# Root factor of three norms behind their products, splits in the residual, low parts of the down products on GpSimd, modulation sums at other places

## The chip, the cores and the metric

The kernel runs on one core of one Trainium2 chip. The time is the device time of one execution in microseconds (us). Five engines work beside each other: TensorE (PE; its weight loads are the row PEld), VectorE (DVE), ScalarE (ACT), GpSimd (POOL), and SyncE (SP), which only issues transfers. They meet at semaphores alone, and each runs its own instructions in the written order.

## The reference

256 tokens of width 1024 go through three layers, all in float32: a state-space mixer (Mamba2) with a convolutional feed-forward block, a differential attention with the same kind of block, and a layer with sparse attention, a linear recurrence and a third block whose norms are modulated by a vector c. What matters here:

```
rms_norm(x, g) = x * rsqrt(mean(x*x, features) + eps) * g

x = x + mamba2(x)                       # ends in the product "so"
x = x + conv_ffn(x)                     # norm n1, up0, depthwise conv, silu(gate)*up, dn0
k, v = rms_norm(x, kv_ln) @ kv_w        # norm n2, two gains on one x
q    = rms_norm(x, attn_ln) @ q_w       # q and k are normed again per head
x = x + diff_attention(q, k, v)         # ends in the product "ao"
x = x + conv_ffn(x)                     # norm n3, up1, dn1
mod = silu(c) @ w_ada + b_ada           # 6 x 1024 numbers
xn  = rms_norm(x, g_mix) * (1 + sc1) + sh1      # norm n4; qb, kk, kiv, qi, gates
x = x + ga1 * (merged @ w_out)
x = x + ga2 * conv_ffn(rms_norm(x, g_ffn) * (1 + sc2) + sh2)   # n5, up2, dn2
out = rms_norm(x, g_final)              # n6
```

## The kernel before

Activations lie with features on partitions: x is 8 tiles (m = 0 to 7) of 128 features by 256 tokens. Every weight matrix comes in slabs of 1 MB (128 x 2048 numbers), 178 of them, in a ring of three. Float32 products are made from two halves: ACT copies a slab from `raw` into the rounded high part `wh` (L392), DVE subtracts it and leaves the low part `wl` (L399), and PE runs three products for each pair of tiles, `wl*xh`, `wh*xl`, `wh*xh` (L628), 48 to a slab. Activations are split in the same way (`xh` by ACT L1075, `xl` by DVE L1468). On DVE `lo(name, s)` splits the slab two places ahead (LEAD = 2) of slab s of the stream `name`; on ACT `hi(name, s)` does.

The order of the work is written out by hand, engine by engine. A stage that ends in the residual works like this: DVE adds the finished tile m to x (L1493, in the dn stages L1519), ACT squares it (L1057), DVE adds up the squares (L1453). Then comes the norm, on the path from one stage to the next: PE sums the squares over the features (L719, L723), ACT takes the root (L1063), DVE the reciprocal (L1459), PE spreads it over the partitions (L733), DVE multiplies x by gain and factor (L1474), ACT and DVE split the result, and PE starts the next stage as the eight tiles come. Where PE would idle there, it multiplies into a bank that nobody reads (L704, `keep_busy`).

In an up stage each of 22 slabs gives a gate and an up tile. ACT reads a tile from its bank with the last tap and the bias (L1225), DVE adds two more taps from the same bank (L1586, four instructions a slab), ACT takes the silu (L1216), DVE multiplies (L1746), ACT makes the high part `hh` (L1221) and DVE the low part `hl` (L1753) for the down product.

The modulation product is no matmul: `w_ada` comes as 96 pieces of 256 KB through GpSimd's queue into a ring of two (L605), and DVE multiplies and sums each with silu(c) in one instruction (L1440, followed by a short read of the sum). A table gives how many slabs of a stream carry two of these, one ahead of the DVE half of the slab's split and one behind it. The next piece is fetched only when one has been used:

```
ADA = {z..: 1 each, "so": 5, "dn0": 10, k, v, q: 1 each, "ao": 3, "dn1": 10}   # slabs
def lo(name, s):
    ada(name, s)
    split_lo(dve, PL.S[name] + s + LEAD)
    ada(name, s)
def residual(...):
    for s in range(n):
        if s < n - 1:
            lo(name, s)
        ... add tile, give the bank back, accumulate squares
```

## Time and profile before

| what | value |
|---|---|
| median of 3 runs | 1320.35 us (1316.74 to 1323.26) |
| profiled execution | 1323.19 us, span 1321.1 us |
| PE, PEld, DVE, ACT busy | 93%, 90%, 71%, 55% of the span |
| POOL busy | 56.7 us, 96 of its instructions issue `w_ada` |
| granted TensorE clock, mean | 0.97 |
| `keep_busy` products | 250 of about 0.4 us |

The program has no loop over the whole: each stage stands once in the span, so a stage is read from its own stretch. The stretches are: z 107 to 212 us, so to 265, up0 to 398, dn0 to 462, attention to 614, ao to 636, up1 to 770, dn1 to 834, then the third layer. Matmuls overlap, so PE's busy time says little; what counts is where its next product waits, and for whom. In a row of the chain the columns are start, length and piece; in a timeline they are start, length, engine, line, operation, result<-operands, and in brackets the idle time before and its releaser.

### The profile page before, as it was taken

To read this page: it belongs to the slowest core of one execution; us is meant where nothing else is said; L and a number is where in the kernel's file an instruction comes from. 1 tells how busy PE (TensorE), PEld (TensorE's weight loads), DVE (VectorE), ACT (ScalarE), POOL (GpSimd) and SP (SyncE) were. 2 spreads that over 40 slices of the span, in tenths; PEclk is the share of its full clock that TensorE was granted. 3 is DMA by queue.
4 is the path that set the end of the run, shared out by engine and by line. 5 is a ranking of instruction groups with operands and counts; after the bars stand their busy time and mean duration, and the time that the engine had idled before them with its cause. 6 is when DMAs were issued, how large, how long until landed. Compare 5 with 4: busy or idle time off the path is not lost.

```text
span 1321.1 us, 24735 instructions
## 1 busy us (share of the span) xinstructions
PE 1230.6 (93%) x9546; PEld 1184.6 (90%) x9546; DVE 934.0 (71%) x1686; ACT 723.3 (55%) x1073; POOL 56.7 (4%) x115
## 2 busy tenths in 40 slices
PE   6998888999999988888999999899889899999997
PEld 5998787899999988878999999899878799999997
DVE  4977987688877677665887866549755576887743
ACT  4765665365664355554666542546874436666631
POOL 1000000100001101100000001000000000000000
PEclk9899998999999999989999999899999999999999
DMA  6545453655556745522455457443322343555450
GB/s 251 179 158 173 143 204 113 230 181 173 188 183 234 257 168 189 182 97 75 167 189 188 176 207 261 171 160 108 127 85 96 128 160 128 196 186 191 151 199 32
DMA packets 38417, 220.75 MB, mean 167 GB/s; under 512 B 4943, under 2 KB 7488, under 8 KB 16960
## 3 DMA queue, kind: packets, MB, share of 16 engines
q1 hardware_dynamic: 27504, 189.97, 40.9%
q0 software_dynamic: 8112, 26.75, 5.8%
q10 hardware_dynamic: 2720, 2.90, 0.7%
q8 instruction: 57, 0.93, 0.3%
q14 instruction: 24, 0.20, 0.0%
HBM read 218.49 MB, written 1.11 MB: 166 GB/s over the span
## 4 chain that ended last, share of the span: by engine, by line
PE 62%; DVE 18%; ACT 10%; DMA 6%; issue 3%; DVEq 0%; POOL 0%; ACTq 0%
PE ps L628 56%; DMA ada_w<-in_w_ada 6%; DVE wl L399 4%; ACT wh L392 3%; DVE ada_w L1440 1%; DVE work L1474 1%; DVE xl L1468 1%; PE ps_idle L704 1%; DVE small L1819 1%; PE ps L817 1%; DVE work L1701 1%; DVE work L1813 1%; DVE work L1615 1%; DVE work L1646 1%; DVE work L1950 1%
## 5 line engine op out<-in xcount | busy, mean ns | idle before, releaser
L628 PE MATMUL ps<-xh,wl 128*128 128x256 f32 x1784 | 515.3, 289 | 13.2 <-DVE wl L399 9.8
L628 PE MATMUL ps<-xl,wh 128*128 128x256 f32 x1784 | 509.7, 286 | 0.0
L628 PE MATMUL ps<-xh,wh 128*128 128x256 f32 x1784 | 509.5, 286 | 0.0
L399 DVE TENSOR_TENSOR wl<-raw,wh 128x2048 fp32r<-128x2048 f32 (+1 forms) x178 | 400.9, 2254 | 133.9 <-ACT wh L392 133.9
L628 PEld LDWEIGHTS ps<-xh,wl 128*128 128x128 f32 x1784 | 347.8, 195 | 20.5 <-DVE wl L399 11.1
L392 ACT ACTIVATE wh<-raw 128x2048 fp32r<-128x2048 f32 (+1 forms) x178 | 333.7, 1878 | 57.5 <-PE ps L628 48.4
L628 PEld LDWEIGHTS ps<-xl,wh 128*128 128x128 f32 x1784 | 347.7, 195 | 0.5 <-issue 0.2
L628 PEld LDWEIGHTS ps<-xh,wh 128*128 128x128 f32 x1784 | 347.4, 195 | 0.0
L628 PE MATMUL ps<-actr,wh 128*128 128x256 f32 x1888 | 341.1, 283 | 0.0
L628 PEld LDWEIGHTS ps<-actr,wh 128*128 128x128 f32 x1888 | 295.0, 192 | 0.1
L628 PE MATMUL ps<-actr,wl 128*128 128x256 f32 x944 | 269.2, 285 | 7.2 <-DVE wl L399 4.7
L628 PEld LDWEIGHTS ps<-actr,wl 128*128 128x128 f32 x944 | 181.5, 192 | 10.0 <-DVE wl L399 5.9
L1586 DVE SCALAR_TENSOR_TENSOR work<-ps,vecs,work 128x255 f32<-128x255 f32 (+1 forms) x336 | 144.5, 476 | 50.7 <-ACT work L1225 41.7
L1225 ACT ACTIVATE work<-ps,vecs 128x256 f32<-128x256 f32 x132 | 74.2, 564 | 140.6 <-PE ps L628 140.3
L1057 ACT ACTIVATE work<-x 128x256 f32<-128x256 f32 x56 | 22.4, 418 | 137.0 <-DVE x L1519 42.9
L1440 DVE CUSTOM_DVE_ANT_0 ada_w<-ada_w,cact 128x512 f32<-128x512 f32 x96 | 65.2, 686 | 43.6 <-DMA ada_w<-in_w_ada 43.3
L605 POOL DMA_DIRECT2D ada_w<-in_w_ada x96 | 51.9, 541 | 748.5 <-DVE ada_sum L1440 747.6
L704 PE MATMUL ps_idle<-tri,ident 128*128 128x256 f32 x250 | 64.1, 399 | 0.0
L704 PEld LDWEIGHTS ps_idle<-tri,ident 128*128 128x128 f32 x250 | 47.0, 199 | 6.8 <-issue 1.5
L1258 ACT ACTIVATE work<-work,small 128x128 f32<-128x128 f32 (+1 forms) x48 | 21.5, 450 | 31.0 <-DVE small L1819 31.0
L1216 ACT ACTIVATE work<-work 128x256 f32<-128x256 f32 x66 | 26.6, 403 | 3.6 <-DVE work L1586 3.6
L1753 DVE TENSOR_TENSOR actr<-work,actr 128x256 f32 (+1 forms) x66 | 27.6, 419 | 0.5 <-ACT actr L1221 0.2
(252 smaller groups left out, 1045.5 us busy)
## 6 DMA issues: line engine op xcount, KB each, us to landing
raw<-in_up SPq DMA_DIRECT2D x66, 1024.0 KB, 4.9
ada_w<-in_w_ada POOLq DMA_DIRECT2D x96, 256.0 KB, 4.3
raw<-in_xbc SPq DMA_DIRECT2D x12, 1024.0 KB, 5.1
raw<-in_z SPq DMA_DIRECT2D x8, 1024.0 KB, 6.7
raw<-in_so SPq DMA_DIRECT2D x8, 1024.0 KB, 6.7
raw<-in_dn0a SPq DMA_DIRECT2D x8, 1024.0 KB, 5.5
raw<-in_dn1a SPq DMA_DIRECT2D x8, 1024.0 KB, 5.4
raw<-in_dn2a SPq DMA_DIRECT2D x8, 1024.0 KB, 4.9
```

The lines of the kernel that those rows point to most:

```text
L392: nc.scalar.activation(wh[:, b % RING, 0:n], raw[:, b % RING, 0:n], ACT.Copy).then_inc(hi_done, 1)
L399: nc.vector.tensor_tensor(wl[:, b % RING, 0:n], raw[:, b % RING, 0:n], wh[:, b % RING, 0:n].bitcast(F32), ALU.subtract).then_inc(lo_done, 1)
L605: pool.dma_start(ada_w[:, a % ARING, :], io["w_ada"][a // 2][:, 512 * (a % 2):512 * (a % 2) + 512])\
L628: mm = nc.tensor.matmul(o, l, r, start=start and n == 0, stop=stop and n == 2)
L704: nc.tensor.matmul(ps_idle[:, 0:T], ident[:, :], tri[:, 0:2, :].rearrange("p a b -> p (a b)"), start=True, stop=True)
L1057: A(sq[:, m % 2, :], x[:, m, :], ACT.Square).then_inc(sq_done, 1)
L1216: A(gsil[:, (j - 1) % RING, :], pre[:, 2 * ((j - 1) % RING), :], ACT.Silu)\
L1225: A(pre[:, 2 * (j % RING) + t, :], bank(tile_group(up, j, t))[:, 0:T], ACT.Identity, scale=vdyn(f"up_w{f}", 88 + 2 * s + t), bias=vdyn(f"u ...
L1258: A(lg[:, cols], lg[:, cols], ACT.Exp, scale=-1.0, bias=mins[:, q, row + i:row + i + 1], accum_out=sums_[:, row + i:row + i + 1]).then_inc ...
L1440: V.tensor_tensor_reduce(out=w, in0=w, in1=cact[:, 512 * half:512 * half + 512], scale=1.0, scalar=0.0, op0=ALU.mult, op1=ALU.add, accum_o ...
L1586: return V.scalar_tensor_tensor(dst[:, d:T], src[:, 0:T - d], w, dst[:, d:T], ALU.mult, ALU.add)
L1753: V.tensor_tensor(dst, hbuf[:, (j - 2) % RING, :], src.bitcast(F32), ALU.subtract)\
```

## The change

- **Root factor.** For n1, n2 and n3 the products of the next stage take x times gain, without the factor. The gain and the split of each tile m come right after its residual add: ACT copies with the gain as scale, DVE makes the low part in one instruction (`gained_low`). The last slab of these residuals now runs `hi` and `lo` too. PE sums the squares after the first tile of the first slab and spreads the reciprocal after its second; DVE copies the spread factor into `rstd`, and multiplies each tile by it as it leaves its bank (two instructions more for each slab of up0 and up1, k and q). The taps then read that copy. v takes the factor as a scale in its ACT copy. The gain of q goes into that of k. The seven `keep_busy` products of each of the three norms are gone.
- **Second input of n2.** `x2h`, `x2l` for q are made after the last tile of dn0, eight copies on ACT and eight instructions on DVE.
- **Low parts.** `hl` of all three blocks is made by GpSimd (`hidden_low`), which therefore issues the pieces of `w_ada` in four stretches, between these loops.
- **Modulation sums.** They leave z, k, q and v; so, ao, dn0 and dn1 now carry two on every slab, qb, kk, kiv, qi, woa and wor get the rest. The first half of `mod` is added up before n4, the second before the residual of wout.

```
-ADA = {**{f"z{half}{gr}": 1 for gr in range(4) for half in "ab"}, "so": 5, "dn0": 10,
-       **{f"{w}{s}": 1 for w in "kv" for s in range(4)}, "q0": 1, "q1": 1, "q2": 1, "q3": 1, "ao": 3, "dn1": 10}
+ADA = {"so": 8, "dn0": 12, "ao": 4, "dn1": 12, "qb": 2, "kk": 1, "kiv": 1, "qi": 2, "woa": 2, "wor": 4}
 assert sum(ADA.values()) == 48
+DEFERRED = {"n1": (1, "ffn_ln0"), "n2": (2, "kv_ln"), "n3": (4, "ffn_ln1")}
+XN_USES = {0: 0, 5: 1, 6: 2, 7: 3}
...
-            for a in range(96):
-                if a >= ARING:
-                    pool.wait_ge(ada_used, a - ARING + 1)
-                pool.dma_start(ada_w[:, a % ARING, :], io["w_ada"][a // 2][:, 512 * (a % 2):512 * (a % 2) + 512])\
-                    .then_inc(ada_in[a % ARING], 16)
...
+            def modulation_weights(first, last):
+                for a in range(first, last):
+                    if a >= ARING:
+                        pool.wait_ge(ada_used, a - ARING + 1)
+                    pool.dma_start(ada_w[:, a % ARING, :],
+                                   io["w_ada"][a // 2][:, 512 * (a % 2):512 * (a % 2) + 512])\
+                        .then_inc(ada_in[a % ARING], 16)
+            def hidden_low(f):
+                def stage(i, j):
+                    s = RING * i + j
+                    pool.wait_ge(hh_done, NF * f + s + 1)
+                    dst = hl[:, bass.ds(s, 1), :] if not isinstance(i, int) else hl[:, s, :]
+                    src = hh[:, bass.ds(s, 1), :] if not isinstance(i, int) else hh[:, s, :]
+                    nc.gpsimd.tensor_tensor(dst, hbuf[:, j % RING, :], src.bitcast(F32), ALU.subtract)\
+                        .then_inc(low_done, 1)
+                repeat(pool, NF, stage)
+            modulation_weights(0, 16 + ARING)
+            hidden_low(0)
+            modulation_weights(16 + ARING, 48 + ARING)
+            hidden_low(1)
+            modulation_weights(48 + ARING, 72 + ARING)
...
+            modulation_weights(72 + ARING, 96)
+            hidden_low(2)
...
+                    if deferred and isinstance(i, int) and i == 0 and j == 0:
+                        for t in range(2):
+                            acquire(pe, g0 + t)
+                            for k in range(kts):
+                                if t == 0:
+                                    ready(k)
+                                off = k * width + t * P
+                                mm = mm3(bank(g0 + t)[:, 0:T], (wh[:, r, off:off + P], wl[:, r, off:off + P]),
+                                         (X[0][:, k, :], X[1][:, k, :]), k == 0, k == kts - 1, False)
+                            mm.then_inc(half_done if t == 0 else slab_done, 1)
+                            (norm_squares if t == 0 else norm_factor)(*deferred)
+                        return
...
+            def norm_squares(name, r):
+                g = PL.G[name]
+                acquire(pe, g)
+                acquire(pe, g + 1)
+                sum_of_two([bank(g), bank(g + 1)], r).then_inc(misc_done, 1)
+            def norm_factor(name, r):
+                pe.wait_ge(rstd_done, r + 1)
+                over_features(bank(PL.G[name] + 1), rinv_t).then_inc(misc_done, 1)
...
-                norm_sum(norm, r)
-                stream(f"up{f}", (xh, xl), x_ready(use))
+                if norm in DEFERRED:
+                    stream(f"up{f}", (xh, xl), x_ready(use), deferred=(norm, r))
+                else:
+                    norm_sum(norm, r)
+                    stream(f"up{f}", (xh, xl), x_ready(use))
                 stream(f"dn{f}", (hh, hl), lambda k: pe.wait_ge(low_done, LOW0 + NF * f + k + 1))
             ffn(0, "n1", 1, 1)
-            norm_sum("n2", 2)
...
-                    if s < n - 1:
+                    if to or s < n - 1:
                         hi(name, s)
                     for m, g in last_of(s):
+                        if to:
+                            given_back(act, g)
+                            A(xh[:, m, :], x[:, m, :], ACT.Copy, scale=vec(DEFERRED[to][1], m)).then_inc(xh_done, 1)
                         square(r, m, g)
...
+                        if norm_name in DEFERRED:
+                            act.wait_ge(conv_step, taps0 + 4 * s - 1)
+                        else:
+                            given_back(act, tile_group(up, j - 1, 0), i)
...
+                            if norm_name in DEFERRED:
+                                given_back(act, tile_group(up, j, t), i)
+                                src = scaled[:, 2 * (j % RING) + t, :]
+                            else:
+                                wait_tile(act, up, i, j, t)
+                                src = bank(tile_group(up, j, t))[:, 0:T]
...
+            ffn(0, "n1", [], {}, 1, None, "n2")
+            for m in range(KD):
+                A(x2h[:, m, :], x[:, m, :], ACT.Copy, scale=vec("attn_ln", m)).then_inc(xh_done, 1)
+            norm("n2", [])
...
+                    given_back(act, g)
...
-                    A(squares(what, m), bank(g)[:, 0:T], ACT.Square).then_inc(kq2_done, 1)
...
+                    A(squares(what, m), dst[:, m, :], ACT.Square).then_inc(kq2_done, 1)
...
+            def gained_low(use, gain, m, h_, l_):
+                dve.wait_ge(xh_done, 8 * use + m + 1)
+                V.scalar_tensor_tensor(l_[:, m, :], x[:, m, :], vec(gain, m), h_[:, m, :].bitcast(F32),
+                                       ALU.mult, ALU.subtract).then_inc(xl_done, 1)
+            def tile_added(r, m, to):
+                if to and m == 7:
+                    gained_low(*DEFERRED[to], m, xh, xl)
+                if m:
+                    accumulate(r, m - 1)
+                if to and m < 7:
+                    gained_low(*DEFERRED[to], m, xh, xl)
+            def norm_factor(name):
+                g = PL.G[name] + 1
+                given_back(dve, g - 1)
+                V.reciprocal(rinv_t, rms_t).then_inc(rstd_done, 1)
+                wait_misc(dve, name, 1)
+                give_back(V.tensor_copy(rstd, bank(g)[:, 0:T]), g)
+                given_back(dve, g)
+            def residual(name, r, n, tiles, scale=None, to=None):
                 for s in range(n):
-                    if s < n - 1:
+                    if to or s < n - 1:
                         lo(name, s)
...
-                        if m:
-                            accumulate(r, m - 1)
+                        tile_added(r, m, to)
...
-                norm(*norm_args)
+            residual("so", 1, 8, lambda s: [(s, PL.G["so"] + s, 0, 1)], to="n1")
+            def ffn(f, norm_args, r, scale=None, to=None):
+                deferred = norm_args[0] in DEFERRED
+                if deferred:
+                    norm_factor(norm_args[0])
+                else:
+                    norm(*norm_args)
...
+                    if deferred and inside(i, j, 0, NF):
+                        for t in range(2):
+                            wait_tile(dve, up, i, j, t)
+                            give_back(V.tensor_tensor(scaled[:, 2 * (j % RING) + t, :],
+                                                      bank(tile_group(up, j, t))[:, 0:T], rstd, ALU.mult),
+                                      tile_group(up, j, t))
...
-                    if inside(i, j, 2, NF):
-                        dve.wait_ge(hh_done, NF * f + s - 1)
-                        at = s - 2
-                        dst = hl[:, bass.ds(at, 1), :] if not isinstance(i, int) else hl[:, at, :]
-                        src = hh[:, bass.ds(at, 1), :] if not isinstance(i, int) else hh[:, at, :]
-                        V.tensor_tensor(dst, hbuf[:, (j - 2) % RING, :], src.bitcast(F32), ALU.subtract)\
-                            .then_inc(low_done, 1)
...
+                                src = scaled[:, 2 * (j % RING) + t, :] if deferred else bank(tile_group(up, j, t))
...
+                repeat(dve, NF, stage, 1)
+                residual3(dn, r + 1, scale, to)
+            ffn(0, ("n1",), 1, to="n2")
+            for m in range(KD):
+                gained_low(3, "attn_ln", m, x2h, x2l)
+            norm_factor("n2")
...
+            def scale_tiles(name, s, f):
+                for t in range(2):
+                    m, g = 2 * s + t, PL.G[f"{name}{s}"] + t
+                    wait_tile(dve, f"{name}{s}", 0, 0, t)
+                    give_back(V.tensor_tensor(f[:, m, :], bank(g)[:, 0:T], rstd, ALU.mult), g)
...
-            dve.wait_ge(ada_used, 96)
...
+            def modulation(a, b):
+                dve.wait_ge(ada_used, 2 * b)
+                step.add(V.tensor_tensor(mod[:, a:b], halves[:, a:b, 0], vec("b_ada", a, b - a), ALU.add))
+                step.wait()
+                step.add(V.tensor_tensor(mod[:, a:b], mod[:, a:b], halves[:, a:b, 1], ALU.add))
+                step.wait()
+            modulation(0, 24)
...
+            modulation(24, 48)
+            step.add(V.scalar_tensor_tensor(gs2, mod[:, 32:40], 1.0, vec("g_ffn", 0, 8), ALU.add, ALU.mult))
+            step.wait()
...
```

On DVE at the end of the stage so, before the change: `wl` is the split, L1493 the residual add, L1453 the sum of squares, L1459 and L1474 belong to norm n1.

```order
L399 TENSOR_TENSOR wl<-raw,wh 128x2048
L1493 TENSOR_TENSOR x<-ps,x 128x256
L1453 TENSOR_TENSOR work<-work 128x256
L1493 TENSOR_TENSOR x<-ps,x 128x256
L1453 TENSOR_TENSOR work<-work 128x256
L1459 RECIPROCAL small<-small 128x2
L1474 SCALAR_TENSOR_TENSOR work<-x,vecs,ps 128x256 x2
```

And the same place after it: L1509 is the modulation sum with its read, L402 the split, L1583 the residual add, L1555 the new low part, L1573 the copy of the factor.

```order
L1509 ISA ada_w,ada_sum<-ada_w,cact 128x512
L1509 ISA ada_sum 128x1
L402 TENSOR_TENSOR wl<-raw,wh 128x2048
L1509 ISA ada_w,ada_sum<-ada_w,cact 128x512
L1509 ISA ada_sum 128x1
L1583 TENSOR_TENSOR x<-ps,x 128x256
L1555 SCALAR_TENSOR_TENSOR xl<-x,vecs,xh 128x256
L1522 TENSOR_TENSOR work<-work 128x256
L1571 RECIPROCAL small<-small 128x2
L1573 COPY work<-ps 128x256
```

The add of the last tile now stands behind a split and two modulation sums; before, nothing but the sum of squares stood between the last two adds.

On PE between so and up0, before the change: L704 are the products nobody reads, L719 and L723 the sums, L733 the spreading.

```order
L704 MATMUL ps_idle<-tri,ident 128x256 x2
L719 MATMUL ps<-tri,work 128x1 x2
L723 MATMUL ps<-tri,work 128x1 x2
L704 MATMUL ps_idle<-tri,ident 128x256 x2
L733 MATMUL ps<-ident,small 128x128 x2
L704 MATMUL ps_idle<-tri,ident 128x256 x3
L628 MATMUL ps<-xh,wl 128x256
```

After it: L656 are the products of up0's first slab, L760 and L764 the sums, L774 the spreading.

```order
L656 MATMUL ps<-xh,wh 128x256
L760 MATMUL ps<-tri,work 128x1 x2
L764 MATMUL ps<-tri,work 128x1 x2
L656 MATMUL ps<-xh,wl 128x256
...
L656 MATMUL ps<-xh,wh 128x256
L774 MATMUL ps<-ident,small 128x128 x2
L656 MATMUL ps<-xh,wl 128x256
```

The sums moved behind 24 products, the spreading behind 48, and no filler is left.

On DVE within an up stage, one slab before the change and one after: L1746 and L1847 are the product with the silu, L1753 the low part `hl`, L1586 and L1674 the taps, L1836 the new multiplication by the factor.

```order
L399 TENSOR_TENSOR wl<-raw,wh 128x2048
L1746 TENSOR_TENSOR work<-work 128x256
L1753 TENSOR_TENSOR actr<-work,actr 128x256
L1586 SCALAR_TENSOR_TENSOR work<-ps,vecs,work 128x255 x2
L1586 SCALAR_TENSOR_TENSOR work<-ps,vecs,work 128x254 x2
```

```order
L402 TENSOR_TENSOR wl<-raw,wh 128x2048
L1836 TENSOR_TENSOR work<-ps,work 128x256 x2
L1847 TENSOR_TENSOR work<-work 128x256
L1674 SCALAR_TENSOR_TENSOR work<-work,vecs 128x255 x2
L1674 SCALAR_TENSOR_TENSOR work<-work,vecs 128x254 x2
```

Two instructions came, one went, and the taps no longer read a bank (`ps`).

## Rows read from the trace of the kernel before

**Rows 1.** The page: the chain that ended last, its shares by engine.

```profile
PE 62%; DVE 18%; ACT 10%; DMA 6%; issue 3%; DVEq 0%; POOL 0%; ACTq 0%
```

**Rows 2.** The chain in the stage so: start, length, piece.

```profile
227.67 5.56 DMA ada_w<-in_w_ada
...
247.96 5.77 DMA ada_w<-in_w_ada
...
259.43 6.02 PE ps L628 x48
```

**Rows 3.** Timeline of DVE in the stage so.

```profile
253.75 0.69 DVE L1440 CUSTOM_DVE_ANT_0 ada_w<-ada_w,cact 128x512 f32<-128x512 f32 x1 [1.18 <-DMA ada_w<-in_w_ada]
...
254.37 0.42 DVE L1493 TENSOR_TENSOR x<-ps,x 128x256 f32<-128x256 f32 x1
...
257.08 2.29 DVE L399 TENSOR_TENSOR wl<-raw,wh 128x2048 fp32r<-128x2048 f32 x1 [1.96 <-ACT wh L392]
```

**Rows 4.** Timeline of PE around norm n1.

```profile
266.39 0.58 PE L719 MATMUL ps<-tri,work 128*128 128x1 f32 x4
...
268.22 0.61 PE L733 MATMUL ps<-ident,small 128*128 128x128 f32 x4
...
277.47 0.39 PE L628 MATMUL ps<-xh,wl 128*128 128x256 f32 x1 [1.08 <-DVE wl L399]
```

**Rows 5.** Timeline of PE: first product of q, first of v.

```profile
475.46 0.35 PE L628 MATMUL ps<-actr,wl 128*128 128x256 f32 x1 [2.47 <-DVE actr L1468]
...
483.98 0.38 PE L628 MATMUL ps<-wl,xh 128*128 128x256 f32 x1 [0.90 <-DVE wl L399]
```

**Rows 6.** Timeline of PE: second slab of up1.

```profile
648.26 0.39 PE L628 MATMUL ps<-xh,wl 128*128 128x256 f32 x1 [1.08 <-DVE wl L399]
```

**Rows 7.** The chain in the stage z, the first and last of ten.

```profile
122.52 0.60 DVE ada_w L1440
...
189.13 0.60 DVE ada_w L1440
```

**Rows 8.** Timeline of PE in the third layer, after an idle stretch.

```profile
987.43 0.88 PE L890 MATMUL ps<-ident,work 128*128 128x128 f32 x3 [4.26 <-DVE work L2031]
```

**Rows 9.** Windows: busy times of PE, PEld, DVE, ACT, POOL, then clock, DMA, GB/s.

```profile
986.30:996.50 10.20, 8.40 (x32) 6.68 (x33) 4.95 (x11) 4.20 (x10) 0.00 (x0) 0.50 0.01 2
```

**Rows 10.** The chain in the third layer's gates.

```profile
992.06 7.95 PE ps L628 x48
```

**Rows 11.** Timeline of DVE at the end of dn0.

```profile
457.66 0.69 DVE L1440 CUSTOM_DVE_ANT_0 ada_w<-ada_w,cact 128x512 f32<-128x512 f32 x1 [1.28 <-DMA ada_w<-in_w_ada]
...
462.08 0.42 DVE L1519 TENSOR_TENSOR x<-ps,x 128x256 f32<-128x256 f32 x1 [0.84 <-PE ps L628]
```

**Rows 12.** Timeline of DVE in ao: the last modulation sum.

```profile
632.33 0.68 DVE L1440 CUSTOM_DVE_ANT_0 ada_w<-ada_w,cact 128x512 f32<-128x512 f32 x1
```

**Rows 13.** Timeline of DVE in up0, steady state.

```profile
353.49 1.26 DVE L1586 SCALAR_TENSOR_TENSOR work<-ps,vecs,work 128x255 f32<-128x255 f32 x3 [0.71 <-ACT work L1225]
355.18 2.29 DVE L399 TENSOR_TENSOR wl<-raw,wh 128x2048 fp32r<-128x2048 f32 x1 [0.43 <-ACT wh L392]
```

**Rows 14.** Timeline of ACT in up0, steady state.

```profile
352.78 0.57 ACT L1225 ACTIVATE work<-ps,vecs 128x256 f32<-128x256 f32 x1 [2.24 <-PE ps L628]
353.25 1.91 ACT L392 ACTIVATE wh<-raw 128x2048 fp32r<-128x2048 f32 x1
...
358.54 0.57 ACT L1225 ACTIVATE work<-ps,vecs 128x256 f32<-128x256 f32 x1 [2.25 <-PE ps L628]
```

**Rows 15.** Timeline of DVE at the end of dn1.

```profile
829.32 0.69 DVE L1440 CUSTOM_DVE_ANT_0 ada_w<-ada_w,cact 128x512 f32<-128x512 f32 x1
...
834.07 0.42 DVE L1519 TENSOR_TENSOR x<-ps,x 128x256 f32<-128x256 f32 x1 [1.18 <-PE ps L628]
```

**Rows 16.** Timeline of DVE in the attention stage.

```profile
502.01 0.69 DVE L1440 CUSTOM_DVE_ANT_0 ada_w<-ada_w,cact 128x512 f32<-128x512 f32 x1 [1.87 <-DMA ada_w<-in_w_ada]
```

**Rows 17.** Groups by line on POOL: its one operation of 128x256 with an operand.

```profile
L611 POOL TENSOR_SCALAR_AFFINE_SELECT work<-work 128x256 f32<-128x256 f32 x1 | 0.4, 397 | 0.1
```

89 lines of the change are left out of this document (40 added, 49 removed).

## The prediction, made before the result was known

> **What bounds the kernel now.** I read the chain of waits first. 62% of it is PE [rows 1], so what can be won is the time in which PE waits at a seam between two stages, and what can be lost is a new wait there. Then I went through the chain stage by stage, with the timelines of DVE, ACT and PE beside it.
>
> In the stage so the chain does not run through PE. It runs through the fetches of the modulation weights: four pieces of 5.56 to 5.97 us in a row, the first at 227.67, the last at 247.96 [rows 2]. From first to last that is 20.29 us for three slabs, 6.76 us a slab, where PE needs 6.02 for its 48 products [rows 2]. The timeline of DVE shows how: the second sum of a slab (L1440) waits 1.18 us for its piece, the residual add (L1493) stands behind it, ACT's next high part behind that add, and the next split waits 1.96 us for ACT [rows 3]. Slabs 5 to 7 of so carry no sums before the change, and there the stage recovers.
>
> At norm n1 the order is sums, factor, split, products. PE ends so at 265.45 (259.43 + 6.02, [rows 2]); the second slab of up0 starts at 277.47, held by its split [rows 4]. So the seam takes 12.0 us for one slab's 6.0 of products. At n2 the first product of q comes at 475.46 after 2.47 us of waiting [rows 5]; at n3 the second slab of up1 at 648.26 [rows 6].
>
> **The change part by part.** The sum is made against the profiled execution, 1323.2 us, which lies 2.8 above the median of the runs.
>
> *Sums out of z.* Ten of the 16 stand on the chain with 0.60 us each [rows 7]. Some stand in front of a split whose high part is nearly late anyway, so of 6.0 I take 5.2. Ends: half of it, 3.0, and all 16, 9.6. **-5.2.**
>
> *Seam so to up0.* As meant, the seam would be 6.0 of products, four summing products (1.0: 0.58 for two [rows 4], twice, overlapped) and 0.6 for the spreading [rows 4]: 7.6 instead of 12.0, a gain of 4.4. But the last add of so now stands behind a slab with two sums. The last sum before the change starts at 253.75 [rows 3]; three more slabs at the pace of 6.76 put the new last one at 274.0. Then 0.62 for the sum, 0.42 for the add of tile 7 [rows 3], and about as much with its handover for ACT's copy and again for the low part, both on a tile of the same size: 276.0. PE has done the products of tiles 0 to 6 of its first slab long before and waits some six us. Then 0.4 for tile 7, 1.0 for the sums, 3.0 for the second tile, 0.6 for the spreading: 281.0 against 277.47, +3.5. And the clock: after an idle stretch of 4.26 us [rows 8] the granted clock was 0.50, the lower of the two levels, for the next ten us [rows 9], and 48 products took 7.95 instead of 6.02 [rows 2, 10]. The fillers that kept PE at work here are gone, so I add 1.5 of these 1.9. Ends: -4.4 (no wait) and +9 (two such stretches). **+5.0.**
>
> *Seam dn0 to k and q.* The same mechanism: the last sum starts at 457.66 after 1.28 of waiting, the last add at 462.08 is held by PE [rows 11]. Two more slabs with sums at 6.76 put the last sum at 471.2. Its two adds, copies and low parts end 2.7 later, tile 7's products 0.4 later at 474.3; with 1.0 + 3.0 + 0.6 q starts at 478.9 against 475.46 [rows 5]: +3.4, clock 1.5, and 0.5 because the last tile of up0 gets one operation more (0.42, the duration of an add [rows 3]) before dn0's first split. The eight copies and low parts for q, 8 x 0.42 = 3.4 us, lie under PE's 1.0 and 3.0 of sums and second tile. Ends: -5.8 (13.4 from PE's end of dn0 at 462.04 down to 7.6) and +9. **+5.4.**
>
> *Seam ao to up1.* The last sum runs at 632.33 without a wait [rows 12]. One more slab puts it at 639.4: 6.1 for high part, split and sum (1.91 + 2.29 [rows 13, 14] and what stands between), 1.0 for the two new low parts. The last tile is split 3.1 later, its products end at 642.9, the second slab follows 4.6 later at 647.5 against 648.26 [rows 6]: -0.8, clock 1.5. Ends -4.4 and +3. **+0.7.**
>
> *Seam dn1 to n4* (this norm is not deferred). The last sum starts at 829.32, the last add at 834.07 [rows 15]. With one more slab of sums in front of it, at about 6.3, the adds come at 836.2 and 836.5: +2.4, and the 0.5 from up1's end. Ends 0 and +4.5. **+2.9.**
>
> *Attention.* A sum that waited 1.87 us and took 0.6 stood ahead of the scores of the second pair of heads [rows 16]; two multiplications by the factor, at most 0.42 each [rows 3], take its place: -1.7 with their overlap. The split of the first v slab, for which PE waited 0.90 [rows 5], is no longer behind the norm: -0.9. Elsewhere the multiplications stand where sums stood, and PE waits for other things. Ends -6 and -1. **-2.6.**
>
> *Up stages.* Per slab of up0 and up1 DVE loses one instruction and gains two. The loop that could bind runs over two engines: ACT's read of a tile (0.57, of which 0.47 before the next starts), high part 1.91, DVE's split 2.29, the two multiplications 0.42 each [rows 3, 13, 14]; DVE starts an instruction some 0.07 before the last one ends (0.69 long, 0.62 from start to start [rows 3]). That is 0.47 + 1.93 + 2.21 + 0.34 + 0.45, 5.4 with the handovers, 5.5 if both reads are in it. PE's period is 5.76 (358.54 less 352.78 [rows 14]). It fits, with 0.2 to spare and two slabs of lead. GpSimd's part is hidden under DVE's split of a later slab. The row nearest to its price is a 128x256 selection of 0.40 [rows 17], with one operand instead of two: 0.4 to 0.8. Below nothing it cannot be worth, since PE has no wait there to give back. **0**, ends 0 and +20.
>
> Here the Trainium skill speaks against the change. "SBUF — State Buffer", section "Who interferes with whom", says that a VectorE instruction with two inputs in SBUF and a GpSimd instruction that reads SBUF exclude each other, whichever starts first. No run here shows it, since GpSimd computes nothing beside DVE before the change. By "GPSIMD Engine Reference", section 3.1, 2048 elements take 4497 ns, so an estimate for 256 is 0.56 us. By that rule the splits, the silu product and now the taps could each be held that long once a slab; without it nothing changes.
>
> *The rest.* Twelve slabs of the third layer get two sums: hidden behind PE, but for the last of qi, ahead of the index scores, and five small instructions of the second half of `mod`. **+1.0**, ends 0 and +6.
>
> Sum: -5.2 + 5.0 + 5.4 + 0.7 + 2.9 - 2.6 + 1.0 = +7.2. 1323.2 + 7.2 = 1330.4; against the median, 1327.5.
>
> **Rivals.** (1) *The sums don't hold the seams*: the pieces land sooner at the ends of the stages. For: in ao the last sum waits for nothing [rows 12]. Against: [rows 2, 3, 11]. Without waits the loop of so is 6.0 a slab (ACT 1.91, split 2.29, sum 0.62, add 0.42 and two tiles on ACT), tile 7 comes at 272 and the seam costs 1.0; n2 gains its 5.8, n3 1.5, n4 loses nothing, z and attention stay, the rest is 0.5: -5.2 + 1.0 - 5.8 - 1.5 - 2.6 + 0.5 = -13.6, **1306.7**. (2) *DVE binds the up stages*: each GpSimd instruction stops DVE for its whole 0.4 to 0.8 us. It decides once the loop of 5.5 grows beyond 5.76, and then costs up to 0.45 on each of 44 slabs, less two slabs of lead: +8 to +20 on the forecast, in the middle **1341.5**. For: the spare of 0.2. Against: it falls where the multiplications read a bank. (3) *The parts cancel*: no loss of clock at the three seams and all ten sums of z come back, 1327.5 - 4.5 - 0.8 - 3 for attention: **1319**.
>
> **How the numbers follow.** Forecast 0.50 (own range 1319 to 1337), rival 1 0.22, rival 2 0.10, rival 3 0.18. About 0.5%, 6.6 us, is what a measurement tells from no change. The forecast lies just beyond: of its 0.50, 0.33 are slower, 0.17 the same. Rival 1: 0.20 faster, 0.02 same. Rival 2: slower. Rival 3: 0.14 same, 0.02 on either side. Faster 0.22, same 0.33, slower 0.45. The range takes rival 1 in and most of rival 2: 1305 to 1341.
>
> **What would show it.** In the profile after: PE waits of several us within the first slab of up0 and of k, released by the low part of tile 7 (L1555), with a granted clock of 0.50 behind them, and the chain through `ada_w` up to these points. z ends about 5 us earlier. In up0 the splits keep a period of 5.76; 6 or more there is rival 2. No wait longer than a us at the seams, and q within 8 us of dn0's end, is rival 1, and the forecast is wrong.

## The result, and the profile after

The changed kernel takes 1333.74 us in the median (1330.98 to 1337.0) beside 1320.73 before. The ratio of the means is 1.0102, with a 95% interval of 1.0067 to 1.0138; a second measurement (e11 below) gave 1.0092 (1.0059 to 1.0124). It is slower, by 12 to 13 us; the forecast was 1327.5, +7.2. The two profiled executions lie nearer to each other, 1330.98 against 1323.19 (spans 1329.2 and 1321.1): the one of before is among the longest of its kernel and the one of after is the shortest. What follows splits the 8.1 us between these two spans; the other 4 to 5 are not assigned to a place.

DVE splits one weight slab after another, 178 in all, in the same order in both kernels. The start of the same split in both traces so gives marks that can be compared stage by stage:

```
stage, up to the split of            before    after   so far   in stage  forecast
start, second slab of z               96.22    94.47    -1.75     -1.75      0
z, second slab of so                 195.68   189.57    -6.11     -4.36     -5.2
so, n1, fifth slab of up0            285.92   284.34    -1.58     +4.53     +5.0
up0, third slab of dn0               404.48   404.01    -0.47     +1.11      0
dn0, n2, fourth slab of k/q/v        485.06   489.48    +4.42     +4.89     +5.4
attention, third slab of ao          616.29   615.96    -0.33     -4.75     -2.6
ao, n3, fifth slab of up1            656.72   663.01    +6.29     +6.62     +0.7
up1, third slab of dn1               775.27   782.03    +6.76     +0.47      0
dn1, n4, first slab of qi            865.12   872.80    +7.68     +0.92     +2.9
rest, third slab of dn2             1252.61  1260.76    +8.15     +0.47     +1.0
```

The first row isn't the change's: nothing of it runs there. Of the rest, so and dn0 came out near the forecast, n4 below it, ao far above. One trace does not settle the single rows, though. A second trace of the changed kernel (e11) gives the rows from z on as -3.2, +5.2, +1.1, +1.8, -5.2, +7.1, +0.5, +4.7 and +0.9: dn0 and n4 move by 3 to 4 us between two executions of the same program.

These marks are also DVE's, and DVE splits ahead of PE by a lead that the change makes smaller. The forecast gave most of its times at the seams (the places where one stage hands over to the next) as starts on PE. On PE the same 8.1 us divide otherwise (the row for so has the start of the program in it):

```
first product on PE of          before    after   so far  in stretch  forecast  e11
so                              212.78   206.66    -6.12     -6.12      -5.2    -4.8
up0, second slab                277.47   272.41    -5.06     +1.06      +5.0    +1.8
dn0                             398.52   393.45    -5.07     -0.01       0       0.0
q                               475.46   483.29    +7.83    +12.90      +5.4    +9.8
ao                              612.96   612.63    -0.33     -8.16      -2.6    -8.5
up1, second slab                648.26   651.07    +2.81     +3.14      +0.7    +3.6
dn1                             769.32   772.11    +2.79     -0.02       0       0.0
third layer, first slab         848.79   855.92    +7.13     +4.34      +2.9    +8.0
```

Three of these starts in the changed kernel, beside those of before in [rows 4, 5, 6]:

```profile
272.41 0.36 PE L656 MATMUL ps<-xh,wl 128*128 128x256 f32 x1
...
483.29 0.36 PE L656 MATMUL ps<-actr,wl 128*128 128x256 f32 x1
...
651.07 0.36 PE L656 MATMUL ps<-xh,wl 128*128 128x256 f32 x1
```

So the seam of so costs PE only 1.1 us by the end of up0's first slab, and up0 costs it nothing. DVE's splits are 4.5 us late by then, which PE does not feel as long as they are ahead of it. In dn0 they no longer are: there PE waits four times for a weight split, 6.1 us together, where before it waited for none, the granted clock falls to 0.50 twice (426 to 428 and from 462 on), and dn0 on PE takes 73.6 us, not 63.5.

On the page, PE's share of the chain fell from 62% [rows 1], and among the costly groups stands a wait that did not exist before: PE for the low part of a residual tile, L1555.

```profile
PE 50%; DVE 18%; ACT 15%; DMA 8%; issue 8%; ACTq 0%; DVEq 0%; SPq 0%
L656 PE MATMUL ps<-xh,wl 128*128 128x256 f32 x1784 | 521.6, 292 | 25.0 <-DVE xl L1555 15.4
```

The timeline of PE shows where most of the 15.4 us are: within the first slab of up0, of k and of up1, ahead of the last tiles.

```profile
265.18 0.58 PE L656 MATMUL ps<-xh,wl 128*128 128x256 f32 x1 [5.16 <-DVE xl L1555]
...
474.08 0.58 PE L656 MATMUL ps<-xh,wl 128*128 128x256 f32 x1 [4.87 <-DVE xl L1555]
...
642.28 0.39 PE L656 MATMUL ps<-xh,wl 128*128 128x256 f32 x1 [4.22 <-DVE xl L1555]
```

Around the end of the first two of them the windows (columns as in [rows 9]) show a granted clock of 0.50, the lower level, for 6.8 and 10.2 us; behind the third it is 0.50 from 643.1 to 649.9.

```profile
264.20:271.00 6.80, 5.82 (x27) 5.82 (x28) 0.98 (x3) 2.78 (x4) 0.36 (x1) 0.50 0.54 196
472.50:482.70 10.20, 8.23 (x37) 7.94 (x38) 5.68 (x17) 6.77 (x14) 0.54 (x1) 0.50 0.33 119
```

The chain in so answers to [rows 2]. Now it holds one piece of w_ada, not four; behind that piece the links are ACT's high part, DVE's split, a sum, an add, in turn, up to tile 7:

```profile
245.31 5.85 DMA ada_w<-in_w_ada
...
258.99 1.81 ACT wh L395
260.83 2.29 DVE wl L402
263.12 0.60 DVE ada_w L1509
263.73 0.35 DVE x L1583
264.10 0.52 ACT xh L1142
264.64 0.49 DVE xl L1555
265.18 1.01 PE ps L656 x3
```

The last add, at 263.65, stands directly behind a weight split of 2.29 us which had to wait for ACT's high part of 1.81. PE had done with so at 256.4. In ao it is the same, and the splits lie 7.33 us apart (623.28, 630.61, 637.93), where PE needs 5.8 to 6.0:

```profile
623.28 2.29 DVE L402 TENSOR_TENSOR wl<-raw,wh 128x2048 fp32r<-128x2048 f32 x1 [1.01 <-ACT wh L395]
630.61 2.29 DVE L402 TENSOR_TENSOR wl<-raw,wh 128x2048 fp32r<-128x2048 f32 x1 [1.01 <-ACT wh L395]
...
633.42 0.42 DVE L1583 TENSOR_TENSOR x<-ps,x 128x256 f32<-128x256 f32 x1
634.42 0.48 DVE L1555 SCALAR_TENSOR_TENSOR xl<-x,vecs,xh 128x256 fp32r<-128x256 f32 x1 [0.24 <-ACT xh L1142]
634.83 0.42 DVE L1583 TENSOR_TENSOR x<-ps,x 128x256 f32<-128x256 f32 x1
635.82 0.48 DVE L1555 SCALAR_TENSOR_TENSOR xl<-x,vecs,xh 128x256 fp32r<-128x256 f32 x1 [0.24 <-ACT xh L1142]
636.22 0.69 DVE L1509 CUSTOM_DVE_ANT_0 ada_w<-ada_w,cact 128x512 f32<-128x512 f32 x1
637.93 2.29 DVE L402 TENSOR_TENSOR wl<-raw,wh 128x2048 fp32r<-128x2048 f32 x1 [1.01 <-ACT wh L395]
```

Each tile goes DVE, ACT, DVE (add, high part, low part), and the second tile starts when the first is through; ACT's next high part of a weight slab stands behind both, and the next split behind that. In dn0 DVE waits for pieces instead, 1.5 to 3.3 us nearly every slab, and three slabs take 18.0, 18.0 and 19.1 us (from 404.01, 422.03 and 440.06), where the kernel before took 15.8, 16.6 and 17.8 (e11: 16.2, 17.9 and 18.1):

```profile
404.01 1.76 DVE L402 TENSOR_TENSOR wl<-raw,wh 128x1536 fp32r<-128x1536 f32 x1 [2.77 <-ACT wh L395]
422.03 1.76 DVE L402 TENSOR_TENSOR wl<-raw,wh 128x1536 fp32r<-128x1536 f32 x1 [0.58 <-ACT wh L395]
435.37 0.69 DVE L1509 CUSTOM_DVE_ANT_0 ada_w<-ada_w,cact 128x512 f32<-128x512 f32 x1 [2.85 <-DMA ada_w<-in_w_ada]
440.06 1.76 DVE L402 TENSOR_TENSOR wl<-raw,wh 128x1536 fp32r<-128x1536 f32 x1 [0.58 <-ACT wh L395]
```

### The profile page after: what moved, and what is told of

Same layout as the page of the kernel before. It is cut to its first block, busy times and chain, and to the rows that moved or that the text cites. A ratio compares the mean times of both kernels' runs of the same rounds, so it can differ in the third digit from the quotient of the medians.

```text
span 1329.2 us, 24806 instructions
## 1 busy us (share of the span) xinstructions
PE 1231.1 (93%) x9504; PEld 1189.0 (89%) x9504; DVE 955.0 (72%) x1698; ACT 719.5 (54%) x1057; POOL 189.0 (14%) x181
## 4 chain that ended last, share of the span: by engine, by line
PE 50%; DVE 18%; ACT 15%; DMA 8%; issue 8%; ACTq 0%; DVEq 0%; SPq 0%
PE ps L656 44%; DMA ada_w<-in_w_ada 7%; ACT wh L395 6%; DVE wl L402 5%; DVE ada_w L1509 2%; DVE small L1925 1%; PE ps L870 1%; ACT work L1293 1%; DVE work L1540 1%; DMA raw<-in_xbc 1%; DVE work L1836 1%; DVE work L2062 1%; DVE work L1703 1%; DVE work L1919 1%; PE ps_idle L745 0%
## 5 line engine op out<-in xcount | busy, mean ns | idle before, releaser
L656 PE MATMUL ps<-xh,wl 128*128 128x256 f32 x1784 | 521.6, 292 | 25.0 <-DVE xl L1555 15.4
L656 PE MATMUL ps<-xl,wh 128*128 128x256 f32 x1784 | 515.0, 289 | 0.0
L656 PE MATMUL ps<-xh,wh 128*128 128x256 f32 x1784 | 514.3, 288 | 0.0
L402 DVE TENSOR_TENSOR wl<-raw,wh 128x2048 fp32r<-128x2048 f32 (+1 forms) x178 | 401.1, 2254 | 123.4 <-ACT wh L395 123.3
L656 PEld LDWEIGHTS ps<-xh,wl 128*128 128x128 f32 x1784 | 352.8, 198 | 32.0 <-DVE xl L1555 16.5
L656 PEld LDWEIGHTS ps<-xl,wh 128*128 128x128 f32 x1784 | 352.9, 198 | 0.5 <-issue 0.2
L656 PEld LDWEIGHTS ps<-xh,wh 128*128 128x128 f32 x1784 | 352.6, 198 | 0.0
L656 PE MATMUL ps<-actr,wh 128*128 128x256 f32 x1888 | 344.5, 285 | 0.0
L656 PEld LDWEIGHTS ps<-actr,wh 128*128 128x128 f32 x1888 | 298.1, 194 | 0.1
L656 PE MATMUL ps<-actr,wl 128*128 128x256 f32 x944 | 272.1, 288 | 9.2 <-DVE wl L402 9.0
L656 PEld LDWEIGHTS ps<-actr,wl 128*128 128x128 f32 x944 | 183.4, 194 | 13.1 <-DVE wl L402 11.2
L624 POOL TENSOR_TENSOR actr<-work,actr 128x256 f32 (+1 forms) x66 | 131.1, 1989 | 311.9 <-ACT actr L1284 311.9
L1293 ACT ACTIVATE work<-work,vecs 128x256 f32<-128x256 f32 x88 | 48.2, 594 | 105.7 <-DVE work L1836 105.7
L1509 DVE CUSTOM_DVE_ANT_0 ada_w<-ada_w,cact 128x512 f32<-128x512 f32 x96 | 65.4, 689 | 50.5 <-DMA ada_w<-in_w_ada 49.8
L1674 DVE SCALAR_TENSOR_TENSOR work<-work,vecs 128x255 f32<-128x255 f32 (+2 forms) x200 | 88.4, 481 | 17.8 <-ACT work L1293 13.2
L1674 DVE SCALAR_TENSOR_TENSOR work<-ps,vecs,work 128x255 f32<-128x255 f32 (+1 forms) x160 | 67.8, 475 | 17.3 <-ACT work L1293 9.6
L1142 ACT ACTIVATE xh<-x,vecs 128x256 fp32r<-128x256 f32 x24 | 12.2, 509 | 89.6 <-DVE x L1608 46.2
L745 PE MATMUL ps_idle<-tri,ident 128*128 128x256 f32 x208 | 51.7, 393 | 0.0
L1293 ACT ACTIVATE work<-ps,vecs 128x256 f32<-128x256 f32 x44 | 24.7, 563 | 46.9 <-PE ps L656 46.8
```

The costliest lines, as they stand in the source:

```text
L402: nc.vector.tensor_tensor(wl[:, b % RING, 0:n], raw[:, b % RING, 0:n], wh[:, b % RING, 0:n].bitcast(F32), ALU.subtract).then_inc(lo_done, 1)
L624: nc.gpsimd.tensor_tensor(dst, hbuf[:, j % RING, :], src.bitcast(F32), ALU.subtract)\
L656: mm = nc.tensor.matmul(o, l, r, start=start and n == 0, stop=stop and n == 2)
L745: nc.tensor.matmul(ps_idle[:, 0:T], ident[:, :], tri[:, 0:2, :].rearrange("p a b -> p (a b)"), start=True, stop=True)
L1293: A(pre[:, 2 * (j % RING) + t, :], src, ACT.Identity, scale=vdyn(f"up_w{f}", 88 + 2 * s + t), bias=vdyn(f"up_b{f}", 2 * s + t))\
L1509: V.tensor_tensor_reduce(out=w, in0=w, in1=cact[:, 512 * half:512 * half + 512], scale=1.0, scalar=0.0, op0=ALU.mult, op1=ALU.add, accum_o ...
```

## The experiments

Two theories stood against each other. S, the prediction's: the fetches of the modulation weights pace the last tiles. L: it is the order itself, the last add behind one more high part and split, and the trips between DVE and ACT. All ratios are to the kernel before, run on the same chip.

**e1: the last tile ahead of the last split.**

```
-                    if to or s < n - 1:
+                    if s < n - 1:
                         lo(name, s)            # and hi on ACT
 ...
                 accumulate(r, 7)
+                if to:
+                    lo(name, n - 1)
```

> Edit: in the last slab of so, dn0 and ao the residual add and the split of the last tile stand ahead of the split of the slab two places on (hi on ACT, lo on DVE with its sums), not behind it. Theory L (the changed order itself: the last add waits for one more split of a weight slab, which waits for ACT's high part, and the sums only add 0.7 us each): PE's waits before tile 7 (5.16 at up0, 4.87 at k0, 4.22 at up1 in the changed kernel) fall to under 1 us each, and the half clock behind them goes: 10 to 17 us off the changed kernel, about 1320. Theory S (the prediction's: the pieces of the modulation weights pace the last tile): the sums of the slabs before still hold the add, the three waits keep 2 us or more, 5 to 8 us off, about 1327.

1314.44 us, ratio 0.996 (0.9941 to 0.998): 17 to 19 below the changed kernel, at the upper end of what L expects or just above it. The three waits of PE became:

```profile
263.11 0.39 PE L656 MATMUL ps<-xh,wl 128*128 128x256 f32 x1 [0.63 <-DVE xl L1557]
...
460.33 0.39 PE L656 MATMUL ps<-xh,wl 128*128 128x256 f32 x1 [1.61 <-DVE xl L1557]
...
628.28 0.39 PE L656 MATMUL ps<-xh,wl 128*128 128x256 f32 x1 [0.73 <-DVE xl L1557]
```

The one at k stays above the 1 us that L allowed. The granted clock no longer fell at up0 and up1. The fetches run as in the changed kernel, and only the last two sums of each stage stand elsewhere.

**e2: no sums in the last slabs.**

```
-ADA = {"so": 8, "dn0": 12, "ao": 4, "dn1": 12, "qb": 2, ...
+ADA = {"so": 6, "dn0": 10, "ao": 3, "dn1": 12, "qb": 2, ..., "xr1" to "xr3", "ga0", "ga1": 1 each, ...
```

> Edit: only the table of the modulation sums: so 6 instead of 8 slabs, dn0 10 instead of 12, ao 3 instead of 4, and five slabs of the third layer carry them instead; the order of split and add stays. Theory S: no sum stands in front of the last adds, the three waits of 5.16, 4.87 and 4.22 us go to about 1 us, 10 to 14 us off the changed kernel, about 1322. Theory L: the last add still stands behind a high part of 1.9 us and a split of 2.3 us; only 1.4 us of sums go at each seam (2.8 at most where two slabs are clean): 3 to 6 us off, about 1329.

1321.59 us, ratio 1.0018 (0.9998 to 1.0037): 10 to 12 below the changed kernel, the amount of S, but from one seam only:

```profile
263.57 0.58 PE L656 MATMUL ps<-xh,wl 128*128 128x256 f32 x1 [3.93 <-DVE xl L1555]
...
466.77 0.39 PE L656 MATMUL ps<-xh,wl 128*128 128x256 f32 x1 [0.72 <-DVE xl L1555]
...
628.90 0.39 PE L656 MATMUL ps<-xh,wl 128*128 128x256 f32 x1 [3.60 <-DVE xl L1555]
```

At up0 and up1 the wait shrank by 1.2 and 0.6, the length of the sums, as L has it. At k it went, as S has it.

**e3: tiles split one slab later.** As e1, and `hi`/`lo` of the next slab stand ahead of the high and low parts of a finished tile.

```
-                    lo(name, s); add tile; tile_added(r, m, to)
+                    lo(name, s); tiles_split(r, tiles of slab s - 1, to); add both tiles
```

> Edit: as e1, and in so, dn0 and ao the high and low parts of a finished tile come one slab later, behind the next slab's split, with the adds of both tiles one after the other; only the last tiles are split at once. Theory L: the trips between DVE and ACT (add, high part, low part, add, high part, low part) that stand ahead of the next slab's high part go out of the loop. Period of three slabs in dn0 from 18.0 back to 16 to 16.5, of a slab in ao from 7.33 to about 5.9: 3 to 6 us more than e1 in dn0, 1 to 2 in ao, together 14 to 22 us off the changed kernel, about 1315. Theory S: dn0 stays near 17.5 to 18, since the pieces pace it: no more than 1 us beyond e1.

1307.9 us, ratio 0.9906 (0.9877 to 0.9936): 24 to 26 below the changed kernel, more than L expects. Three slabs in dn0 take 14.0, 16.6 and 16.6 us with all twelve slabs of sums and all fetches:

```profile
396.28 1.76 DVE L402 TENSOR_TENSOR wl<-raw,wh 128x1536 fp32r<-128x1536 f32 x1 [2.77 <-ACT wh L395]
...
410.32 1.75 DVE L402 TENSOR_TENSOR wl<-raw,wh 128x1536 fp32r<-128x1536 f32 x1
...
426.96 1.76 DVE L402 TENSOR_TENSOR wl<-raw,wh 128x1536 fp32r<-128x1536 f32 x1
...
443.57 1.75 DVE L402 TENSOR_TENSOR wl<-raw,wh 128x1536 fp32r<-128x1536 f32 x1
```

**e4: no fetches.**

```
-            modulation_weights(0, 16 + ARING)      # and three more stretches
+            modulation_weights(0, ARING)
-                    dve.wait_ge(ada_in[a % ARING], 16 * (a // ARING + 1))
+                    wait for the piece only if a < ARING; later sums read cact instead
```

> Edit: the changed kernel with only the first two pieces of w_ada fetched; all 96 sums run, but 94 of them on other numbers that lie ready, so mod is not the reference's. It leaves out 24 MB of transfers and every wait for them. Theory S: without the pace of the pieces the last tiles come in time, all three waits of PE go under 1 us: 12 to 16 us off the changed kernel. Theory L: so has one wait of 0.86 us for a piece and ao none, so the waits of 5.16 and 4.22 stay within 1 us; dn0, where each slab waits 1.5 to 3.3 us for a piece, falls from 18.0 for three slabs to about 16, and its seam by 1 to 3: 5 to 8 us off, dn1 1 to 2 more.

1311.55 us, ratio 0.9934 (0.991 to 0.996). This kernel leaves out what the sums need, so its `mod` is not the reference's. Both theories missed the time: the gain is larger than either said, and nearly all of it lies in dn0 with n2 (17 us against the changed kernel's first trace, 14 against e11's) and in dn1. The waits at up0 and up1 did not move by more than 0.02 us, as L has it; the one at k is down to 0.78, and dn0's three slabs fell from 18.0 to 13.5.

```profile
267.09 0.58 PE L653 MATMUL ps<-xh,wl 128*128 128x256 f32 x1 [5.16 <-DVE xl L1555]
...
628.29 0.58 PE L653 MATMUL ps<-xh,wl 128*128 128x256 f32 x1 [4.24 <-DVE xl L1555]
```

```profile
405.61 1.76 DVE L402 TENSOR_TENSOR wl<-raw,wh 128x1536 fp32r<-128x1536 f32 x1 [2.77 <-ACT wh L395]
419.08 1.76 DVE L402 TENSOR_TENSOR wl<-raw,wh 128x1536 fp32r<-128x1536 f32 x1 [0.59 <-ACT wh L395]
432.54 1.76 DVE L402 TENSOR_TENSOR wl<-raw,wh 128x1536 fp32r<-128x1536 f32 x1 [0.59 <-ACT wh L395]
```

So there are two mechanisms: the order alone in so and ao, and in dn0 the fetches and the order together, since e3 also brings dn0 down with every fetch in place. Why the fetches bind in dn0 is read from the trace and was not tested: in so the sums lie 2.0 and 3.9 us apart, and a piece takes 4.9 from issue to use (5.9 for two of them). In dn0 two sums stand back to back where no tile lies between them (428.96 and 429.61 in the changed kernel), so both pieces of the ring are asked for at once, and DVE waits for them together.

**e5: multiplications ahead of the split in up0 and up1.**

```
-   split_lo(next but one); multiply both tiles by rstd
+   multiply both tiles by rstd; split_lo(next but one)
```

> Edit: in up0 and up1 of the changed kernel DVE multiplies the two tiles of a slab by the factor ahead of the split of the slab two places on, not behind it. Theory A (the loop ACT read, high part, split, multiplication, ACT read is what sets 5.80 us a slab): with the split out of the loop the period is PE's 5.76, 0.04 x 44 = 1.8 us off the changed kernel. Theory B (rival 2 of the prediction: GpSimd's low parts hold DVE): GpSimd still runs beside the split, the period stays at 5.80 or more.

1325.09 us, ratio 1.0034 (1.0012 to 1.0056): about 7 to 9 below the changed kernel, more than the 1.8 expected. In the traces up0 is 2.6 us shorter and up1 2.0 (from the split of their third slab to that of dn's third). The two intervals leave some 5 us of doubt on the difference, so these 4.6 may be all of it. The period is PE's 5.76, as A expects, where the changed kernel has 5.80:

```profile
692.60 2.28 DVE L402 TENSOR_TENSOR wl<-raw,wh 128x2048 fp32r<-128x2048 f32 x1
...
698.36 2.28 DVE L402 TENSOR_TENSOR wl<-raw,wh 128x2048 fp32r<-128x2048 f32 x1
```

In the changed kernel DVE and ACT show the loop: split at 697.62, multiplications behind it, ACT's read of the first tile at 700.49, its high part at 701.49, next split at 703.42.

```profile
697.62 2.29 DVE L402 TENSOR_TENSOR wl<-raw,wh 128x2048 fp32r<-128x2048 f32 x1 [0.42 <-ACT wh L395]
699.83 0.75 DVE L1836 TENSOR_TENSOR work<-ps,work 128x256 f32<-128x256 f32 x2
...
703.42 2.29 DVE L402 TENSOR_TENSOR wl<-raw,wh 128x2048 fp32r<-128x2048 f32 x1 [0.42 <-ACT wh L395]
```

```profile
700.49 1.09 ACT L1293 ACTIVATE work<-work,vecs 128x256 f32<-128x256 f32 x2 [2.30 <-DVE work L1836]
701.49 1.90 ACT L395 ACTIVATE wh<-raw 128x2048 fp32r<-128x2048 f32 x1
```

**e6: the moved sums alone,** on the kernel before.

> Edit: the kernel before, with only the modulation sums moved as in the change (none in z, k, q, v; so 7, dn0 11, ao 3, dn1 11 slabs, since the last slab's split stands in the norm there; the rest in the third layer). The prediction's terms: z 5.2 and attention 2.6 us shorter, dn0 and dn1 one slab of sums more, 0.5 to 1 each: about 6 off the kernel before, 1314. Rival: what z gives is lost again where the sums wait for their pieces (so, dn0, dn1): within 2 us of the kernel before.

1311.65 us, ratio 0.9942 (0.9918 to 0.9965): faster by 8. z is 4.4 us shorter, and the stretch from the fourth slab of k/q/v to the third of ao 9.7, not 2.6. In so, dn0, ao and dn1, with 7, 11, 3 and 11 slabs of sums, less than 1 us is lost or won. These stretches sum to more than the 8 us, in part because the trace of before is of a long execution: its span is 12 us above that of e6.

**e7: low parts back on DVE.**

> Edit: the changed kernel with the low parts of the down products back on DVE, at their old place between the product with the silu and the taps. Theory A: DVE has room there (its loop waits for ACT), period 5.80 as in the changed kernel, the time within 2 us of it: this part of the change is worth nothing in either direction. Theory B (GpSimd holds DVE or ACT in the up stages): the period falls to 5.76 and 2 us or more come off; if DVE is full instead, the period rises to 5.9 or 6.0, 4 to 8 us longer.

1334.99 us, ratio 1.0107 (1.0064 to 1.0149), the same as the changed kernel within the intervals. The splits stand 5.8 us apart as there: GpSimd's part shows no worth here, and no cost.

```profile
693.54 2.29 DVE L402 TENSOR_TENSOR wl<-raw,wh 128x2048 fp32r<-128x2048 f32 x1 [0.42 <-ACT wh L395]
...
699.33 2.29 DVE L402 TENSOR_TENSOR wl<-raw,wh 128x2048 fp32r<-128x2048 f32 x1 [0.42 <-ACT wh L395]
```

**e8: the parts put together** (e3, e5, and at n2 the factor ahead of the low parts for q).

> Edit: e3 and e5 together, and at n2 the reciprocal and the copy of the factor ahead of the eight low parts for q (on ACT the root ahead of the eight copies). Expected from the parts: 1.8 us from the period of 5.76 in up0 and up1, up to 3.3 us from PE's wait at norm n2 and about 2 from the half clock behind it: 4 to 7 us off e3's 1307.9, about 1302.

1304.1 us, ratio 0.9863 (0.983 to 0.9895): 3.8 below e3 in the medians, 5.7 by the ratios, where 4 to 7 was expected; the two intervals overlap. e3 had PE wait 3.34 us for the reciprocal of n2; here it waits 0.17, and the wait that is left is the one at n4, where dn1's sums stand in front of the last adds:

```profile
460.31 0.71 PE L774 MATMUL ps<-ident,small 128*128 128x128 f32 x4 [0.17 <-DVE small L1585]
...
813.32 0.58 PE L760 MATMUL ps<-tri,work 128*128 128x1 f32 x4 [2.98 <-DVE work L1531]
```

**e9: n2 as before, n1 and n3 deferred.** Its table has one slab of sums fewer in dn0 and in dn1, and two more among the gates.

> Edit: e8 with norm n2 done as in the kernel before (factor applied to x ahead of the products, no multiplications of k and q, no scale on v, dn0's tiles not split in the residual); n1 and n3 stay deferred as in e8. From the traces: e8's attention is 5 us shorter than that of the kernel before, e6's, where the sums are gone and nothing is added, 10 us; the multiplications of k and q so cost about 5. At the seam the deferral of n2 gains 4 to 6 in e8. Theory C (deferring n2 is worth nothing even where it is done in a good order): within 3 us of e8's 1304.1. Rival: the seam decides, e9 is 4 to 8 us longer than e8.

1307.31 us, ratio 0.9906 (0.9869 to 0.9943). It is 3.2 above e8 in the medians, and the intervals overlap: whether deferring n2 pays stays open.

**e10: the change with the old table of sums,** and **e11: the changed kernel again** beside it.

> Edit: the changed kernel with the table of the modulation sums of the kernel before (z, k, q, v again; so 5, dn0 10, ao 3, dn1 10), all else as changed. If the two parts only add up: the moved sums alone gave 8.7 us, so this is 8 to 9 longer than the changed kernel, about 1342. If the sums at the ends of so, dn0 and ao harm only together with the deferral (e2 gained 12 by taking them away): 12 of gain against 9 of loss in z and attention, about 1330, within 5 of the changed kernel.

> The changed kernel as it is, on the same chip as e9 and e10, for comparison: 1.007 to 1.014 times the kernel before by the first measurement; both theories say the same.

e10: 1326.48 us, ratio 1.0049 (1.0022 to 1.0077). e11: 1331.69 us, ratio 1.0092. With e6 this makes a square: the sums alone 0.9942, the rest alone 1.0049, both 1.0092. The two effects alone would add up to 0.999, so some 13 us exist only when both are there; by the intervals 7 to 20 (e6's table differs by one slab in four stages, as its expectation says). Where they lie the traces show only roughly: from e10 to e11 dn0 with n2 and dn1 with n4 lose 8.3 us each and so 2.6, z and attention win 4 each. In dn1 no tile is split in the residual, so splitting on the spot is not the whole of it.

**e12: e8 with 10 slabs of sums in dn1, two more among the gates.**

> Edit: e8 with two slabs of modulation sums fewer in dn1 (10 instead of 12) and one each in two slabs of gates of the third layer. In e8 the last sum of dn1 waits 2.86 us for its piece in front of the last adds, and PE waits 2.98 us at norm n4. The prediction's mechanism (a last add behind sums that wait for pieces): that wait goes, 2 to 5 us off e8's 1304.1. Rival: the adds are held by PE anyway, or the two moved slabs cost as much later: within 1.5 us of e8.

1297.45 us, ratio 0.9832 (0.9804 to 0.9859), the fastest here: 1.7% below the kernel before. It is 6.6 us below e8 in the medians and 4 by the ratios, where 2 to 5 was expected; the two intervals overlap. PE's wait at n4 is gone; the last sum now lies 2.8 us ahead of the first of the last two adds.

```profile
807.18 0.69 DVE L1518 CUSTOM_DVE_ANT_0 ada_w<-ada_w,cact 128x512 f32<-128x512 f32 x1 [1.15 <-DMA ada_w<-in_w_ada]
...
810.00 0.41 DVE L1629 TENSOR_TENSOR x<-ps,x 128x256 f32<-128x256 f32 x1
```

## Why the prediction was right, and where not

The direction was right, and the view of the whole too: the deferral gives nothing where the last tile comes late, PE then waits several us inside its first slab, and the clock falls around that wait (0.50 for 6.8 us at up0). The sum, +7.2 against 12 to 13, came out as well as it did partly by luck: on PE, where the forecast set its times, the terms of so, dn0 and attention are off by 4 to 7.5 us, in both directions, and cancel in part. Step by step:

- *z*: -4.4 measured against -5.2; e6 shows the same -4.4 by itself. Right.
- *so to up0*: the late add is right, its size and cause are wrong. The second slab of up0 was forecast to lose 5.0 on PE and lost 1.1 (e11: 1.8); DVE's splits lost 4.5. "The last add of so now stands behind a slab with two sums" put 6.76 us a slab on the fetches. But DVE waited for a piece once in so, the slabs came every 5.93, and e4 took all fetches away without moving the wait of 5.16. The pace of 6.76 is that of one trace: in e6, in the order of the kernel before, the slabs of so come every 5.93 on average too. What holds the add is the split of the slab two places on and ACT's high part ahead of it, which the change also runs in the last slab (e1). I had them in the sum as part of the period, not as the thing to remove. The sign named beforehand, the chain through `ada_w` up to the wait, failed here: the chain holds one piece. And the tile's low part ended at 265.1, some 5 us sooner than predicted (276.0 less the 6.1 by which so began sooner), and PE was 4 sooner at its wait: that the wait of 5.16 is near the six us forecast is luck.
- *dn0 to k and q*: the mechanism is right, the pace of the fetches, as e2 and e4 show, but the size is not: q's first product lost 12.9 us on PE (e11: 9.8), where 5.4 was forecast. By DVE's marks it is +4.9, in e11 only +1.8, because there the late splits of so are already counted. It acts from the third slab on and not only in the two added ones: the splits in the residual delay ACT's high part (420.53 against 418.80 in the first group of three), the sum behind it and the fetch behind that. dn1 has the same sums and no such split: from its third to its last split 50.5 us, against 55.2 in dn0 (e11: 49.8 and 52.1).
- *ao to up1*: this step failed, +6.6 on DVE and +3.1 on PE, against +0.7. It added "6.1 for high part, split and sum" once, for the one new slab. The two tiles of every slab now go through DVE and ACT one after the other in front of the next high part, which makes the period 7.33; at the end tile 6 is 4.2 us late. Most of the loss is the order of the last slab alone: e1 keeps the period of 7.33 and has a wait of 0.73. e3 also takes the trips out of the loop, and the wait disappears.
- *dn1 to n4*: +0.9 on DVE and +4.3 on PE against +2.9 (e11: 4.7 and 8.0). The mechanism is right: the last sum waited 2.13 us for its piece in front of the adds, and e12 removed the wait of 2.98 that e8 had there. The size is open.
- *Attention*: -4.8 on DVE and -8.2 on PE, against -2.6. The sums cost more than the one wait I priced: e6 gains 9.7 there. The difference to -4.8, 5 us, is about what the sixteen multiplications of k and q take back, though by subtraction only; in the other traces with the same attention DVE's figure lies between -2.7 and -5.6.
- *Up stages*: 0 was predicted, and on PE it is 0 in both (121.0 to 121.1 us from the second slab to dn's first product, before and after). DVE's splits lose +1.1 and +0.5 of their lead. The term left out is the time from a semaphore to the instruction behind it inside the rolled loop. ACT's read starts 0.25 us after the first multiplication ends (699.83 + 0.42 to 700.49); two register instructions of ACT lie between, at 700.27 and 700.39. In the first slabs, which are written out, it starts after 0.03, and the period is 5.60. With it the loop is 5.80, not 5.5, and the spare of 0.2 is gone; this is read from these rows, and no run took it out alone. e5 takes the split out of the loop and gets PE's 5.76.
- *Rival 1* (the sums don't hold the seams) fell for dn0 and held for so and ao, where something else did. *Rival 2* fell: e7, and DVE's splits keep their 2.29. *Rival 3* fell: the clock was lost, and the three seams cost 14 to 17 us together.

## What to carry to other kernels

Before work is put into a loop that two engines share, add up the loop with every handover between them, not the busy time of each; a stage that seems to have room may have none. Work that the next stage needs goes ahead of work that it needs two slabs later, in the last round above all. And two changes that are each judged on the kernel before can spoil each other: here the moved sums alone won 8 us, and beside the deferral they lost about 5 (e10 to e11). Last, marks on one engine do not tell what another lost: late splits cost PE nothing in up0, where they were still ahead of it, and showed on PE only in dn0.
